# Moving the query convolution of a hybrid mLSTM/attention block from VectorE to GpSimd

## The chip, the cores and the metric

One Trainium2 chip, eight cores, each running the same program on its own inputs and exchanging nothing with the others. The metric is the device time of one execution in microseconds (us), that of the slowest core. In the profile PE is TensorE (PEld its weight loads), DVE is VectorE, ACT is ScalarE, POOL or Pool is GpSimd, SP the engine that issues the DMAs.

## The reference, cut to what matters

A decoder block on 1024 tokens of width 1024. Two branches start from one projection `z = u @ w_in`: an mLSTM with 4 heads of 128 and a latent attention with 8 heads. Two sigmoid gates (`gate_m`, `gate_a`, 1024 columns each) merge the branches, and a SwiGLU FFN follows.

```
def causal_conv(x, w, b):                      # M_CONV = 4 taps
    xp = pad(x, 3 rows of zeros in front)
    y = b
    for j in range(4): y = y + xp[:, j:j + S] * w[j]
    return y

u = rmsnorm(h, g_mix) * (1 + sc1) + sh1
z = u @ w_in
qm, km, vm, om, ipre, fpre, q_lat, kv_lat, kr_raw, gate_m, gate_a = split(z)
qk = silu(causal_conv(concat(qm, km), conv_w, conv_b))
qm, km = split(qk)
hm = mlstm(qm, km, ...); y_m = (sigmoid(om) * norm(hm)) @ w_branch_m
y = sigmoid(gate_m) * y_m + sigmoid(gate_a) * y_a
```

Here only the convolution of `qm` and its `silu`, and the work beside them, matter.

## The kernel before, in words

**Who does what.** Each core computes the output of 128 of the 1024 tokens (its own tile, the last of its rotated order) and, for the keys, values and latents, whatever the earlier tokens need. Queries, gates and everything behind them are computed for the own 128 tokens alone. Queries and keys lie transposed, features on partitions: `m.qt` is 128 partitions x 4 heads x 128 tokens, so the convolution runs along the free dimension, and its weight of a tap and head is one value per partition, `col(m, "conv_w", ...)`.

**Weights in two halves.** The weights come as panels of 128 x 1024 float32 (512 KB). Each is split in two: ACT writes the high half (`split_hi`, L169, a rounded copy in `m.whi`), DVE the low half (`split_lo`, L176, raw minus high, into `m.wlo`). The subtraction's two inputs and its output are all in SBUF. A product is then three matmuls (`product`, L191 to L193). `m.whi` and `m.wlo` have 4 slots, so the split of panel n waits until PE has used panel n-4 (`w_used`). The raw panels come through a ring of 8 buffers (`raw` and, in the first stage, `ada_raw`): SP issues the load of panel n+8 when the low half of panel n is written (`w_lo`).

**Stages.** The first, `stage_project`, ends with a barrier of all engines (the Block "project"); `stage_mix` and `stage_tail` follow in a second Block. Nothing of the second Block starts on any engine before every engine has come to the end of its list in the first.

**The end of the first stage**, around which the change is made. PE's order: four query panels (`P_QM`, banks 0 to 3), two panels of the attention's queries (`P_QL`), four of the output gate (`P_OM`), then 16 gate panels (`P_G`, called G0 to G15 here), six matmuls of 512 columns for each; from G8 on PE waits for `q_drained`, because banks 0 and 1 are used again.
DVE's list, L708 to L737: low halves of the `P_QM`, `P_QL` and `P_OM` panels; four products that copy the queries out of PSUM with a mask (L711, `q_drained`) into `qin`, a part of the tile `conv`; then, for each tap j of 4, the low half of G_j and four instructions of 128 x 128 (one per head): L718 for tap 0 (times weight, plus bias), L721 for the others (times weight, plus the sum so far); then the low halves of G4 to G15 in one row; then a wait for `ql_rms` and a few small instructions (L727 to L737).
ACT's list, L520 to L544: the high halves up to G3, `qlat` and its squares, the output gate's sigmoid, then for i from 0 to 3: the high halves of the next four gate panels (none for i = 3) and the sigmoid of 512 columns of gates as soon as their four panels are done (L544). For i = 2, ahead of that sigmoid, comes the `Silu` of the convolved queries (L542), which waits for the convolution (`conv_acc`, 5). Silu and Sigmoid each need a table load of ACT.
Pool's list: statistics and rotary angles early, then `latent_scale`, and last `query_scale` (L386 to L390): two instructions on one column that give `ql_rms`, for which DVE waits at L725.
The orders of the lists are written by hand, and each engine works its list strictly in order.

Of the kernel before, what the change touches and what calls it, by code (L numbers as in the profile page):

```python
# [8 lines left out]
ALU, ACT, AX = mybir.AluOpType, mybir.ActivationFunctionType, mybir.AxisListType  # L9
# [3 lines left out]
P = 128  # L13
# [7 lines left out]
MH, MD = 4, 128  # L21
MW = MH * MD
CONV = 4
# [9 lines left out]
HALO = P + CONV  # L33
# [13 lines left out]
P_KM, P_LV, P_V, P_QM, P_QL, P_OM, P_G, P_BM, P_BA, P_OUT, P_FI = 0, 4, 7, 11, 15, 17, 21, 37, 41, 45, 53  # L47
# [73 lines left out]
def col(m, name, n=0):  # L121
    return m.cols[:, COLS[name][0] + n:COLS[name][0] + n + 1]


def kn(ap, k):
    return ap.rearrange("p (k n) -> p k n", k=k)
# [45 lines left out]
def split_lo(dve, m, n):  # L172
    dve.wait_ge(m.w_hi, n + 1)
    if n >= SLOTS:
        dve.wait_ge(m.w_used, n - SLOTS + 1)
    dve.tensor_tensor(m.wlo[:, n % SLOTS, 0:width(n)], raw(m, n), m.whi[:, n % SLOTS, 0:width(n)],  # L176
                      ALU.subtract).then_inc(m.w_lo, 1)
# [18 lines left out]
def banks(m, n, w=BANK):  # L196
    return m.ps[:, n * BANK:n * BANK + w]
# [55 lines left out]
def stage_project(nc, m, io):  # L253
    with ExitStack() as ctx:
        alloc = lambda name, shape, dt=F32: ctx.enter_context(nc.sbuf_tensor(name, shape, dt))
        sem = lambda name: nc.alloc_semaphore(name)
        uhi, ulo = alloc("uhi", [P, KT, S], F32R), alloc("ulo", [P, KT, S], F32R)
        conv = alloc("conv", [P, 2, CONV + S])
# [22 lines left out]
        km_done, km_drained, conv_tap, conv_acc = (sem(n) for n in ("km_done", "km_drained", "conv_tap", "conv_acc"))  # L281
        km_copied = sem("km_copied")
        lat_done, lat_drained, v0_drained, v_done, v_drained = (sem(n) for n in ("lat_done", "lat_drained", "v0_drained", "v_done", "v_drained"))
        q_drained, z_drained = sem("q_drained"), sem("z_drained")
        g_ready, g_soft, lat_sq, lat_rms = sem("g_ready"), sem("g_soft"), sem("lat_sq"), sem("lat_rms")
        pos_ready, ang_ready, sin_ready = sem("pos_ready"), sem("ang_ready"), sem("sin_ready")
        ql_sq, ql_rms = sem("ql_sq"), sem("ql_rms")
# [61 lines left out]
        def _(pool):  # L349
            own = Count(pool, m.pool_own)  # L350
# [27 lines left out]
            def latent_scale():  # L378
                s = m.stat[:, 2 * NC:3 * NC]
                pool.wait_ge(lat_sq, NC)  # L380
                own.then(pool.tensor_scalar(s, s, 1.0 / KVR, EPS, ALU.mult, ALU.add))
                own.wait()
                pool.tensor_tensor(m.stat[:, 3 * NC:4 * NC], s, m.neghalf[:, 0:NC], ALU.pow).then_inc(lat_rms, 1)

            def query_scale():
                s = m.stat[:, 4 * NC:4 * NC + 1]  # L386
                pool.wait_ge(ql_sq, 1)
                own.then(pool.tensor_scalar(s, s, 1.0 / QR, EPS, ALU.mult, ALU.add))
                own.wait()
                pool.tensor_tensor(m.stat[:, 4 * NC + 1:4 * NC + 2], s, m.neghalf[:, 0:1], ALU.pow).then_inc(ql_rms, 1)  # L390

            pool.wait_ge(u_ready, KT + 2)
            pool.memset(m.vaug[:, :, :, MD:VA], 1.0).then_inc(ready, 1)
            latent_scale()
            query_scale()
            m.pool_steps = own.n

        @block.scalar
        def _(act):
            own = Count(act, act_own)  # L400
# [82 lines left out]
            def high(first, n):  # L483
                for p in range(first, first + n):
                    split_hi(act, m, p)
# [52 lines left out]
            for i in range(4):  # L538
                high(P_G + 4 * i + 4, 4 if i < 3 else 0)
                if i == 2:  # L540
                    act.wait_ge(conv_acc, 5)
                    act.activation(m.qt[:, :, :], m.qt[:, :, :], ACT.Silu)  # L542
                act.wait_ge(m.w_used, P_G + 4 * i + 4)
                act.activation(m.gsig[:, i * BANK:(i + 1) * BANK], banks(m, (6 + i) % 8), ACT.Sigmoid).then_inc(z_drained, 1)  # L544

        @block.vector
        def _(dve):
            own = Count(dve, m.dve_own, m.dve_steps)
# [36 lines left out]
            def low(first, n):  # L585
                for p in range(first, first + n):
                    split_lo(dve, m, p)
# [104 lines left out]
            for t in range(NC):  # L692
                dve.scalar_tensor_tensor(out=m.ckv[:, t, :], in0=m.lat[:, t, 0:KVR], scalar=m.stat[:, 3 * NC + t:3 * NC + t + 1],
                                         in1=m.rows[:, R_KV:R_KV + KVR], op0=ALU.mult, op1=ALU.mult)
# [14 lines left out]
            qin = kn(conv[:, 1, 0:MH * HALO], MH)  # L709
            for t in range(MH):  # L710
                dve.tensor_tensor(qin[:, t, :], banks(m, t, HALO), m.const[:, K_QVALID:K_QVALID + HALO], ALU.mult).then_inc(q_drained, 1)  # L711
            dve.wait_ge(q_drained, MH)
            for j in range(CONV):
                low(P_G + j, 1)
                for t in range(MH):
                    w = col(m, "conv_w", j * 2 * MH + t)
                    if j == 0:
                        own.then(dve.tensor_scalar(m.qt[:, t, :], qin[:, t, 1:1 + P], w, col(m, "conv_b", t), ALU.mult, ALU.add))  # L718
                    else:
                        dve.wait_ge(own.sem, own.n - MH + 1)  # L720
                        own.then(dve.scalar_tensor_tensor(out=m.qt[:, t, :], in0=qin[:, t, 1 + j:1 + j + P], scalar=w, in1=m.qt[:, t, :], op0=ALU.mult, op1=ALU.add))  # L721
            own.wait()
            dve.sem_inc(conv_acc, 1)
            low(P_G + CONV, P_BM - P_G - CONV)
            dve.wait_ge(ql_rms, 1)  # L725
            dve.wait_ge(z_drained, 2)
# [1 line left out]
                                     in1=m.rows[:, R_Q:R_Q + QR], op0=ALU.mult, op1=ALU.mult)  # L728
# [958 lines left out]
```

## Time and profile before

| | us |
|---|---|
| two timed runs | 401.41 and 403.88, median 402.65 |
| the profiled execution | 401.04 |
| its span on the slowest core (core 4) | 399.1 |
| spans of the eight cores | 395.3 to 399.1 |
| busy: PE, DVE, ACT, POOL | 359.2, 303.6, 254.6, 37.7 |

A span runs from the first to the last instruction of a core; 1.9 us of the profiled execution's time lie around it. Busy times add up an engine's instructions; Pool is busy 9% of the span.

### The profile page before, as it was taken

The numbers are of one execution on the slowest core, as the hardware profiler recorded it, in microseconds if no ns is written. First come the engines' busy times: TensorE is split into PE (matmuls) and PEld (weight loads), VectorE is DVE, ScalarE is ACT, GpSimd is POOL, SyncE is SP. The second block draws the span as 40 slices with busy tenths as digits, with TensorE's granted clock in tenths as the row PEclk, the third lists the DMA queues.
The fourth block names the chain that finished last, engine by engine and source line by source line (L and its number), as shares of the span: only waits on it lengthen the run. The fifth ranks groups of instructions, "written<-read, shape, count | busy, mean of one in ns | idle before, by whom it ended". The sixth has DMA issues, their size and how long they took to land.

```text
span 399.1 us, 5224 instructions; the slowest of 8 cores (395.3 to 399.1 us)
## 1 busy us (share of the span) xinstructions
PE 359.2 (90%) x1878; PEld 304.2 (76%) x1878; DVE 303.6 (76%) x443; ACT 254.6 (64%) x381; POOL 37.7 (9%) x46
## 2 busy tenths in 40 slices
PE   0477999999999999899999999988979999999992
PEld 0356778899999999587788798865858788887881
DVE  1477998888998436994854756649969999998884
ACT  3474666356553346878987733345869888787762
POOL 0139500000020000000012700100000000000000
PEclk9988999999999999999969999999989999999997
DMA  8999399999887936988200148919999999999951
GB/s 224 329 312 321 117 252 275 334 334 302 261 245 257 303 105 201 263 244 247 71 1 0 60 151 242 330 32 269 348 319 250 324 343 336 348 299 330 345 209 53
DMA packets 26636, 95.64 MB, mean 240 GB/s; under 512 B 2865, under 2 KB 2865, under 8 KB 26610
## 3 DMA queue, kind: packets, MB, share of 16 engines
q1 hardware_dynamic: 26610, 95.31, 75.7%
q8 instruction: 15, 0.25, 0.3%
q14 instruction: 11, 0.09, 0.1%
HBM read 94.77 MB, written 0.52 MB: 239 GB/s over the span
## 4 chain that ended last, share of the span: by engine, by line
issue 27%; PE 14%; DVE 5%; ACT 4%; DMA 2%; POOLq 0%; POOL 0%; DVEq 0%; ACTq 0%
DMA ada_late<-in_w_ada 2%; PE ps L191 2%; PE ps L192 2%; PE ps L1245 2%; PE ps L1226 2%; PE ps L193 2%; DVE wlo L176 1%; PE ps L203 1%; DVE ada_late L1079 1%; PE ps L1186 1%; ACT xraw L966 1%; PE ps L1214 1%; ACT prob L989 1%; ACT whi L169 1%; PE ps L1200 1%
## 5 line engine op out<-in xcount | busy, mean ns | idle before, releaser
L169 ACT ACTIVATE whi<-raw 128x1024 fp32r<-128x1024 f32 (+2 forms) x53 | 54.2, 1034 | 26.5 <-PE ps L193 15.8
L176 DVE TENSOR_TENSOR wlo<-raw,whi 128x1024 fp32r<-128x1024 f32 (+2 forms) x53 | 62.3, 1195 | 7.4 <-ACT whi L169 6.7
L176 DVE TENSOR_TENSOR wlo<-xraw,whi 128x1024 fp32r<-128x1024 f32 x54 | 64.8, 1221 | 4.0 <-ACT whi L169 3.7
L169 ACT ACTIVATE whi<-xraw 128x1024 fp32r<-128x1024 f32 x54 | 56.4, 1059 | 12.5 <-PE ps L193 9.4
L191 PE MATMUL ps<-whi,uhi 128*128 128x296 f32 (+3 forms) x176 | 59.1, 336 | 1.9 <-DVE wlo L176 1.9
L192 PE MATMUL ps<-wlo,uhi 128*128 128x296 f32 (+3 forms) x176 | 58.9, 335 | 0.0
L193 PE MATMUL ps<-whi,ulo 128*128 128x296 f32 (+3 forms) x176 | 58.8, 334 | 0.0
L191 PE MATMUL ps<-uhi,whi 128*128 128x512 f32 (+1 forms) x96 | 35.4, 368 | 3.0 <-DVE ulo L583 3.0
L191 PE MATMUL ps<-whi,u2hi 128*128 128x512 f32 x88 | 36.3, 413 | 1.7 <-DVE u2lo L1434 1.7
L191 PEld LDWEIGHTS ps<-whi,uhi 128*128 128x128 f32 x176 | 33.1, 188 | 5.1 <-DVE wlo L176 3.2
L311 DVE SCALAR_TENSOR_TENSOR ada_raw<-ada_raw,csil 128x1024 f32<-128x1024 f32 x28 | 33.3, 1227 | 4.4 <-DMA ada_raw<-in_w_ada 4.3
L192 PE MATMUL ps<-wlo,u2hi 128*128 128x512 f32 x88 | 35.6, 404 | 0.0
L193 PE MATMUL ps<-whi,u2lo 128*128 128x512 f32 x88 | 35.5, 403 | 0.0
L192 PE MATMUL ps<-ulo,whi 128*128 128x512 f32 (+1 forms) x96 | 35.0, 365 | 0.0
L193 PE MATMUL ps<-uhi,wlo 128*128 128x512 f32 (+1 forms) x96 | 34.9, 364 | 0.0
L193 PEld LDWEIGHTS ps<-whi,ulo 128*128 128x128 f32 x176 | 33.0, 188 | 1.8
L192 PEld LDWEIGHTS ps<-wlo,uhi 128*128 128x128 f32 x176 | 33.1, 188 | 1.6
L750 PE MATMUL ps<-const,arena 128*128 128x128 f32 x64 | 10.5, 332 | 18.7 <-DVE arena L562 15.8
L191 PEld LDWEIGHTS ps<-uhi,whi 128*128 128x128 f32 x96 | 18.8, 196 | 7.8 <-issue 3.2
L750 PEld LDWEIGHTS ps<-const,arena 128*128 128x128 f32 x64 | 9.2, 173 | 19.8 <-issue 18.5
L176 DVE TENSOR_TENSOR wlo<-ada_raw,whi 128x1024 fp32r<-128x1024 f32 x12 | 14.6, 1223 | 11.9 <-ACT whi L169 11.9
L191 PEld LDWEIGHTS ps<-whi,u2hi 128*128 128x128 f32 x88 | 16.9, 193 | 6.1 <-issue 1.9
(275 smaller groups left out, 720.4 us busy)
## 6 DMA issues: line engine op xcount, KB each, us to landing
xraw<-in_panels SPq DMA_DIRECT2D x54, 512.0 KB, 12.3
raw<-in_panels SPq DMA_DIRECT2D x46, 512.0 KB, 10.4
ada_raw<-in_w_ada SPq DMA_DIRECT2D x14, 1024.0 KB, 11.0
gsig<-in_w_ada SPq DMA_DIRECT2D x6, 1024.0 KB, 9.5
ada_raw<-in_panels SPq DMA_DIRECT2D x12, 512.0 KB, 5.1
arena<-in_x SPq DMA_DIRECT2D x4, 1024.0 KB, 13.7
ada_late<-in_w_ada SPq DMA_DIRECT2D x8, 512.0 KB, 5.8
raw<-in_panels SPq DMA_DIRECT2D x4, 384.0 KB, 15.5
```

Source lines behind the costliest of these rows:

```text
L169: act.activation(m.whi[:, n % SLOTS, 0:width(n)], raw(m, n), ACT.Copy).then_inc(m.w_hi, 1)
L176: dve.tensor_tensor(m.wlo[:, n % SLOTS, 0:width(n)], raw(m, n), m.whi[:, n % SLOTS, 0:width(n)], ALU.subtract).then_inc(m.w_lo, 1)
L191: pe.matmul(out, lhs[0], rhs[0], start=start, stop=False)
L192: pe.matmul(out, lhs[0], rhs[1], start=False, stop=False)
L193: return pe.matmul(out, lhs[1], rhs[0], start=False, stop=stop)
L203: mm = pe.matmul(banks(m, bank, D)[:, k * P:(k + 1) * P], m.gcol[:, i * KT + k:i * KT + k + 1].broadcast_to([P, P]), m.ident, start=True, ...
L311: ins = dve.scalar_tensor_tensor(out=w, in0=w, scalar=1.0, in1=csil[:, :], op0=ALU.mult, op1=ALU.mult, accum_out=m.ada[:, 2 * n + i:2 * n ...
L750: mm = pe.transpose(banks(m, XT_BANK[t], D)[:, k * P:(k + 1) * P], xs[:, t, k * P:(k + 1) * P], m.ident)
L966: ins = act.activation(dd[:, t % 4, h * P:(h + 1) * P], src[:, h * P:(h + 1) * P], ACT.Exp, bias=a_[:, t, h:h + 1])
L989: act.activation(prob[:, h % 2, :], banks(m, 2 * (h % 2), S), ACT.Exp, bias=nb[:, h:h + 1], scale=SCALE, accum_out=rs[:, h:h + 1]).then_in ...
L1226: mm = pe.matmul(banks(m, 6, 2 * P), m.ckv[:, t, :], pt[:, t, (g % 2) * 2 * P:(g % 2 + 1) * 2 * P], start=t == 0, stop=t == NC - 1)
L1245: mm = pe.matmul(banks(m, 6 + h // 2)[:, (h % 2) * 256:(h % 2) * 256 + VA], st[:, t, h * P:(h + 1) * P], m.vaug[:, t, h, :], start=t == 0, ...
```

## The change

The convolution of the queries goes from DVE's list to Pool's, between `latent_scale` and `query_scale`. For tap 0 Pool does four `tensor_scalar` (times weight, plus bias) straight into `m.qt`. For each further tap it does four `tensor_scalar` (times weight alone) into a scratch tile `qtap`, which lies in `m.oa`, and one `tensor_tensor` addition of 128 x 512 onto `m.qt`. Pool waits for its own work after each group of four and after each addition. DVE's list then has the low halves of G0 to G15 behind one another. ACT's Silu waits for a new semaphore, `q_conv`.

```diff
+        qtap = kn(m.oa[:, :], MH)
...
             latent_scale()
+            pool.wait_ge(q_drained, MH)
+            qin = kn(conv[:, 1, 0:MH * HALO], MH)
+            for j in range(CONV):
+                for t in range(MH):
+                    w = col(m, "conv_w", j * 2 * MH + t)
+                    if j == 0:
+                        own.then(pool.tensor_scalar(m.qt[:, t, :], qin[:, t, 1:1 + P], w, col(m, "conv_b", t), ALU.mult, ALU.add))
+                    else:
+                        own.then(pool.tensor_scalar(qtap[:, t, :], qin[:, t, 1 + j:1 + j + P], w, None, ALU.mult))
+                own.wait()
+                if j:
+                    own.then(pool.tensor_tensor(m.qt[:, :, :], m.qt[:, :, :], qtap, ALU.add))
+                    own.wait()
+            pool.sem_inc(q_conv, 1)
             query_scale()
...
                 if i == 2:
-                    act.wait_ge(conv_acc, 5)
+                    act.wait_ge(q_conv, 1)
                     act.activation(m.qt[:, :, :], m.qt[:, :, :], ACT.Silu)
...
             dve.wait_ge(q_drained, MH)
-            for j in range(CONV):
-                low(P_G + j, 1)
-                for t in range(MH):
-                    w = col(m, "conv_w", j * 2 * MH + t)
-                    if j == 0:
-                        own.then(dve.tensor_scalar(m.qt[:, t, :], qin[:, t, 1:1 + P], w, col(m, "conv_b", t), ALU.mult, ALU.add))
-                    else:
-                        dve.wait_ge(own.sem, own.n - MH + 1)
-                        own.then(dve.scalar_tensor_tensor(out=m.qt[:, t, :], in0=qin[:, t, 1 + j:1 + j + P], scalar=w, in1=m.qt[:, t, :], op0=ALU.mult, op1=ALU.add))
-            own.wait()
-            dve.sem_inc(conv_acc, 1)
+            low(P_G, CONV)
             low(P_G + CONV, P_BM - P_G - CONV)
```

## Rows read from the trace of the kernel before

**Rows 1.** Spans of the cores and their mean granted clock.
```profile
core 1: 397.7 us, clock 0.990
...
core 4: 399.1 us, clock 0.972
```

**Rows 2.** Waits of core 4 from 150 to 187 us: in total, times, longest.
```profile
PE ps L191 <- DVE wlo L176: 1.9, 3, 0.8
```

**Rows 3.** PE's timeline on core 4: start us, duration us, then what, [idle before].
```profile
160.81 0.39 PE L191 MATMUL ps<-whi,uhi 128*128 128x512 f32 x1
...
168.95 0.51 PE L191 MATMUL ps<-whi,uhi 128*128 128x512 f32 x1 [0.84 <-DVE wlo L176]
169.29 0.39 PE L192 MATMUL ps<-wlo,uhi 128*128 128x512 f32 x1
...
185.62 0.39 PE L193 MATMUL ps<-whi,ulo 128*128 128x512 f32 x1
```

**Rows 4.** ACT's timeline on core 4, at the end of the first stage.
```profile
163.94 3.15 ACT L169 ACTIVATE whi<-raw 128x1024 fp32r<-128x1024 f32 x3
...
181.59 1.28 ACT L542 ACT_TABLE_LOAD   x1
...
184.82 0.60 ACT L544 ACTIVATE gsig<-ps 128x512 f32<-128x512 f32 x1
186.05 0.60 ACT L544 ACTIVATE gsig<-ps 128x512 f32<-128x512 f32 x1 [0.63 <-PE ps L193]
```

**Rows 5.** DVE's timeline on core 4, the same stretch.
```profile
157.71 0.89 DVE L711 TENSOR_TENSOR conv<-ps,const 128x132 f32<-128x132 f32 x4
158.64 1.22 DVE L176 TENSOR_TENSOR wlo<-ada_raw,whi 128x1024 fp32r<-128x1024 f32 x1
159.78 1.11 DVE L718 TENSOR_SCALAR qt<-conv,cols 128x128 f32<-128x128 f32 x4
...
161.94 1.14 DVE L721 SCALAR_TENSOR_TENSOR qt<-conv,cols,qt 128x128 f32<-128x128 f32 x4
...
182.75 0.48 DVE L727 SCALAR_TENSOR_TENSOR qlat<-qlat,stat,sq_rows 128x256 f32<-128x256 f32 x1
...
184.10 0.16 DVE L737 TENSOR_TENSOR gcol<-ada,cols 128x8 f32<-128x8 f32 x1
```

**Rows 6.** Pool's timeline on core 4: products, a statistic, and a two-input product of 512 columns.
```profile
32.11 0.30 POOL L368 TENSOR_SCALAR turns<-ang 128x128 f32<-128x128 f32 x1
32.50 1.29 POOL L369 TENSOR_SCALAR turns<-ang 128x128 f32<-128x128 f32 x1
...
160.23 0.20 POOL L388 TENSOR_SCALAR stat<-stat 128x1 f32<-128x1 f32 x1 [46.52 <-ACT sq_rows L533]
160.51 0.56 POOL L390 TENSOR_TENSOR stat<-stat,neghalf 128x1 f32<-128x1 f32 x1
207.35 1.27 POOL L912 TENSOR_TENSOR xraw<-xraw 128x512 f32<-128x512 f32 x1 [46.28 <-ACT xraw L966]
```

**Rows 7.** DVE and Pool on core 4, two-input instructions of both at once.
```profile
223.90 1.81 DVE L1079 SCALAR_TENSOR_TENSOR ada_late<-ada_late,csil 128x1024 f32<-128x1024 f32 x1
...
225.64 2.28 DVE L1079 SCALAR_TENSOR_TENSOR ada_late<-ada_late,csil 128x1024 f32<-128x1024 f32 x1
...
223.36 3.48 POOL L912 TENSOR_TENSOR xraw<-xraw 128x512 f32<-128x512 f32 x2 [1.38 <-ACT xraw L966]
```

**Rows 8.** A low half against a one-input Pool instruction: core 4, then core 0.
```profile
43.89 1.31 DVE L176 TENSOR_TENSOR wlo<-raw,whi 128x1024 fp32r<-128x1024 f32 x1
...
43.31 1.06 POOL L375 TENSOR_SCALAR ang<-ang 128x128 f32<-128x128 f32 x1
...
43.10 1.77 DVE L176 TENSOR_TENSOR wlo<-raw,whi 128x1024 fp32r<-128x1024 f32 x1
...
43.87 1.39 POOL L375 TENSOR_SCALAR ang<-ang 128x128 f32<-128x128 f32 x1
```

**Rows 9.** Busy time by stretch on core 4 (PE, PEld, DVE, ACT, POOL), clock, DMA share, GB/s.
```profile
32.00:34.00 2.00, 0.00 (x0) 0.00 (x0) 1.89 (x5) 1.79 (x3) 1.75 (x4) 1.00 0.99 322
...
36.00:38.00 2.00, 2.00 (x11) 1.90 (x10) 0.21 (x1) 1.03 (x1) 1.75 (x4) 0.50 1.03 336
```

**Rows 10.** The panel loads (L162) of core 4, 140 to 195 us.
```profile
DMA to landing us min/median/max: 3.6/5.5/6.7
```

More of the change, by code:

```diff
@@ L283, in stage_project @@
         lat_done, lat_drained, v0_drained, v_done, v_drained = (sem(n) for n in ("lat_done", "lat_drained", "v0_drained", "v_done", "v_drained"))
-        q_drained, z_drained = sem("q_drained"), sem("z_drained")
+        q_drained, z_drained, q_conv = sem("q_drained"), sem("z_drained"), sem("q_conv")
+        qtap = kn(m.oa[:, :], MH)
         g_ready, g_soft, lat_sq, lat_rms = sem("g_ready"), sem("g_soft"), sem("lat_sq"), sem("lat_rms")
```

## The prediction

> **What bounds the kernel now.** I looked first at the spans of the cores [rows 1]: they lie within 1%, the slowest with the lowest mean clock, so one core can be read for all; I take core 4. The diff touches one place, the end of the first stage, so the next view is that of the waits in this stretch: PE waits three times for a low half of DVE, 1.9 us in all [rows 2], and for nothing else that DVE could give. PE's timeline says what these waits cost. From the second matmul of G4 to the last of G15 there are 70 steps in 16.33 us, 0.2333 us each, so a panel of six takes 1.40 us [rows 3]. G0 begins at 160.81; without a wait G15's last matmul, 95 steps on, would begin at 182.97. It begins at 185.62: the three waits with their restarts cost PE 2.65 us. DVE's timeline shows why: a low half takes 1.14 us from start to start, and behind each of the first four stands a group of convolution instructions of 1.11 to 1.14 us [rows 5], 2.2 us a panel where PE wants one per 1.40.
>
> Last, what ends the stage. ACT's last instruction, the sigmoid of the last gate bank, waits for PE and runs from 186.05 to 186.65; the one before it is through the table load for Silu at 181.59, Silu, a table load back, and a sigmoid at 184.82 [rows 4]. So PE ends the stage now, and ACT's chain of Silu is 0.6 us behind it: it is the next late thing.
>
> **What the change takes away.** Sixteen DVE instructions, 4 x 1.14 = 4.6 us. They reach the path only through PE's three waits: 2.65 us of it; the rest becomes idle time of DVE. If nothing else came, G1's low half would be written at about 161.1 (needed at 162.21), and G4's, whose high half ACT begins at 163.94 [rows 4] and ends 1.05 later at 165.0, at about 166.2 (needed at 166.41). PE would run through.
>
> **What it adds: Pool's list.** 16 products of 128 x 128, 3 additions of 128 x 512, and the two statistics behind them. The queries are out of PSUM at 158.60 [rows 5], so Pool starts there. What each costs alone: the addition is a two-input operation of the shape of L912, 1.27 us; a product has 0.30 us at the least and 1.29 us at the most in rows of its shape [rows 6]. None of these takes its factor from a column in SBUF, as the new ones do; that is not shown. With 0.08 us between two instructions (the gap of the two statistics, 160.43 to 160.51 [rows 6]) Pool alone would need 4 x 0.38 + 12 x 0.5 + 3 x 1.35 = 11.6 us and be done by about 171.
>
> But it is not alone. DVE now does nothing but subtractions with two SBUF inputs, and the rows of such instructions beside Pool say what happens. Where Pool's L912 meets DVE's two-input L1079 (1024 columns, like a low half), the two go in turn: DVE's end at 225.71 and 227.92, 2.21 us apart, where back to back it is 1.14; so a two-input instruction of Pool of 512 columns puts 1.07 us into DVE's stream. Pool's pair takes 3.48 where 2 x 1.27 would do [rows 7]. For a one-input product the price is smaller: on core 4 a low half that meets Pool's L375 takes 1.31, 0.09 more than alone, and goes on while Pool's still runs (to 44.37); on core 0 the L375 that was issued during a low half (to 44.87) ends at 45.26, 0.39 behind it [rows 8].
>
> The Trainium skill's "SBUF — State Buffer", section "Who interferes with whom", has a rule that speaks against this change: a DVE instruction with two SBUF inputs contends with a GpSimd instruction that reads SBUF, and the second blocks for the whole of the first. For additions the rows agree (1.07 us); for products they show 0.09 on DVE's side, not a whole product. By the rule taken whole the products would cost DVE as the additions do; that is the second rival.
>
> **The ledger.** From this follows the pattern: whenever a low half ends, Pool's waiting instruction goes in; then the next low half; so one Pool instruction for one low half, at 1.14 + 0.10 = 1.24 us with a product, 2.21 with an addition. Up to G3 DVE has time left. Between G3's low half (to about 163.6) and G4's (from 165.0, since ACT's table load delays its high half) Pool gets two products in at a stretch: six products done when G4's low half ends at 166.25. From there on: 11 low halves to G15 at 1.14 = 12.54, with 9 products at 0.10 = 0.90 and 2 additions at 1.07 = 2.14 between them: G15's low half is written at 181.83. Then Pool's last product ends 0.39 later, and behind a gap of 0.08 its last addition takes 1.27: the convolution is ready at 183.57. PE needs G15 at 160.81 + 15 x 1.40 = 181.81, so it is late by some 0.1 to 0.5 us at one or two panels and ends near 183.7, 2.2 us earlier than before.
>
> But ACT may begin Silu's table load only at 183.6, where it began at 181.59. From that table load to the start of the following sigmoid it is 3.23 us [rows 4], so 186.85; the last sigmoid follows 0.57 later, at 187.4, and ends at 188.0. Before it was 186.65: **the stage ends 1.35 us later**. What is queued behind ACT's wait is exactly this: two sigmoids, two table loads, and the barrier. Pool's `query_scale` now stands behind the convolution; it takes 0.20 + 0.08 + 0.56 us, so `ql_rms` comes at 184.5, and DVE's list from L727 on (from 182.75 to 184.26 before [rows 5], 1.5 us) ends near 186, hidden under ACT. Cover for it is 2 us.
>
> **Edits I cost at nothing.** SP's loads: each is issued when a low half eight panels earlier is written and lands after 6.7 us at the most [rows 10]. G15's load is issued with G7's low half at about 171, so it lands by 177.7; ACT wants it when G11 has been used, about 178. The cover is 0.3 us at the worst landing; at the median of 5.5 it is 1.5. The scratch tile is written again only in the next stage. `sem_inc` and the waits of Pool for itself are in the 0.08.
>
> **The sum.** Against the profiled execution: 401.04 + 1.35 = 402.4 us. The median of the runs shown is 402.65, 1.6 above that execution, and from there the same sum is 404.0. I take the middle of the two bases, 403.2 us.
>
> What of the clock: PE will idle from 183.8 to the barrier at about 188.3. The profile shows such an idle stretch at 32 to 34 us at the full granted clock, and half clock (the 1.2 GHz level) at 36 to 38 [rows 9]. A dip behind the barrier would fall into work that ACT paces at its start; what such dips cost in a whole span is bounded by zero and by 399.1 - 397.7 = 1.4 us, the difference of core 4 (clock 0.972) to core 1 (0.990) [rows 1]. I take zero, as ACT paces that work, and keep 1.4 for the range.
>
> **The rivals.**
> *Pool is not in anybody's way.* If the new products and additions do not meet the low halves as these rows have it, Pool is done at about 171, ACT's chain is hidden again, PE's 2.65 us are won whole and the stage ends at 184.0: 398.4 on the profiled base, 400.0 on the median's. For it: Pool has 21 us for 11.6 us of work. Against it: rows 7 and 8, on the very instruction L176. Chance 0.15.
> *A draw.* If additions hold DVE for less, or if Pool gets two products in where PE's pace leaves DVE idle (1.40 - 1.24 = 0.16 us a panel), the convolution is ready near 181.7 and the stage ends within 0.7 us of before: 400.4 to 401.7 on the one base, 402 to 403.3 on the other. Chance 0.20.
> *Slower: a product holds DVE for all of its 0.39 us.* Then the 9 products of the ledger cost 9 x 0.39 = 3.51 in place of 0.90: G15's low half at 184.4, the convolution at 186.2, the stage's end at 186.2 + 3.23 + 0.57 + 0.60 = 190.6, 3.95 later than before: 405.0, or 406.6 on the median's base. It decides as soon as a low half with a product costs more than PE's 1.40, that is above 0.26 us of hold. For it: the skill's rule, and that a factor from SBUF is one more read. Against it: the 1.31 of rows 8. Chance 0.17. Its extreme is a product that lasts as the longest row, 1.29 us [rows 6]: then it misses the turn behind each low half, 16 x 1.37 + 3 x 1.35 = 26 us of Pool alone plus its waits, the convolution near 190 and some 8 us lost, just over 2%. Chance 0.03.
>
> **Chances and range.** Forecast (slower by 0.7 to 2.5 us) 0.45, the others as said. A measurement of this kernel tells 2% (8 us) from no change; nearly all of these cases lie within it. Faster by over 2% has 0.01, since 2.65 us is all that there is to win; slower by over 2% has 0.04; within 2% 0.95. The range goes from the first rival on the median's base, rounded down to 399.8, to the third one's, 406.6; the clock's 1.4 us on top of the forecast lies inside.
>
> **What would show it.** Right: on Pool 16 products and 3 additions that reach from 158.6 to beyond 182, mostly issued in one low half and ended just behind it; two or three low halves of some 2.2 us, the others 1.2 to 1.35; PE's last gate matmul 2 us earlier than 185.62; ACT idle before the Silu table load, with Pool as releaser; the stage's end at about 188. Wrong: Pool done before 175, with low halves of 1.22 throughout; or products that last over 0.6 us behind a low half; or PE still waiting for low halves at every panel; or a half-clock stretch right behind the barrier that the chain of waits goes through.

## The result and the profile after

The changed kernel takes 406.85 us (median; the kernel before has 402.6 in the same comparison), a ratio of 1.0107 with a 95% interval of 1.0072 to 1.0143: 4.3 us slower, just outside the range that was given, 399.8 to 406.6. In some executions of every version some cores ran at a lowered clock throughout the later stages; the ratios leave those executions out, and "undisturbed" below means a single core whose mean clock in an execution was above 0.955.

To compare places I count from the moment at which the queries are drained (the end of DVE's `qin` group), on every core. "The barrier" is the first instruction of ACT in the second Block, "the first maximum" the first `mx` of DVE in the attention, the next point at which the engines wait for one another.

| us, eight cores of the profiled execution | before | after |
|---|---|---|
| last gate matmul begins | 27.0 | 24.4 (seven cores), 25.6 (one) |
| the convolution ends on Pool | | 27.8 to 28.0 |
| Silu begins | 24.3 | 27.9 to 28.1 |
| the barrier | 28.3 | 31.2 to 31.4 |
| from the barrier to ACT's copy of the rotary keys (`krt`) | 2.88 (all eight) | 5.0 to 5.4 |
| from the barrier to the first maximum | 21.7 (six cores), 22.5, 24.1 | 23.8 to 25.5 |
| from the first maximum to the end of the span | 187.5 to 188.4 | 187.4 to 188.3 |

Pool's timeline of the changed kernel on its slowest core (start, duration, instruction), the queries being drained at 160.06:

```profile
160.18 5.86 POOL L402 TENSOR_SCALAR qt<-conv,cols 128x128 f32<-128x128 f32 x4 [44.62 <-DVE conv L726]
166.14 7.81 POOL L404 TENSOR_SCALAR oa<-conv,cols 128x128 f32<-128x128 f32 x4
174.03 1.91 POOL L407 TENSOR_TENSOR qt<-qt,oa 128x512 f32<-128x512 f32 x1
176.04 6.77 POOL L404 TENSOR_SCALAR oa<-conv,cols 128x128 f32<-128x128 f32 x4
182.90 1.29 POOL L407 TENSOR_TENSOR qt<-qt,oa 128x512 f32<-128x512 f32 x1
184.28 2.34 POOL L404 TENSOR_SCALAR oa<-conv,cols 128x128 f32<-128x128 f32 x4
186.71 1.26 POOL L407 TENSOR_TENSOR qt<-qt,oa 128x512 f32<-128x512 f32 x1
```

Four products of one tap take 7.81 us beside DVE's low halves and 2.34 us once DVE has none left. The view of that line says how long single ones are (min/median/max in ns):

```profile
L404 POOL TENSOR_SCALAR oa<-conv,cols x12: 598/970/2512, 166.1 to 186.0; 128x128 f32<-128x128 f32 x12
```

2.51 us is two low halves and a bit. Not every product takes that long: of the 16, seven that met two low halves took 2.38 to 2.52 us, one that met only the last low half 1.33, and eight that ran while DVE stood or had finished 0.44 to 0.61. The products of tap 0 read two columns (weight and bias), and the two of them that met low halves took 2.52 and 2.49 us, no more than those with one column. DVE, on the other hand, is hardly hurt. Its timeline of the same stretch, beside [rows 5]:

```profile
160.09 4.85 DVE L176 TENSOR_TENSOR wlo<-ada_raw,whi 128x1024 fp32r<-128x1024 f32 x4
166.47 4.73 DVE L176 TENSOR_TENSOR wlo<-raw,whi 128x1024 fp32r<-128x1024 f32 x4 [1.53 <-ACT whi L169]
171.12 5.91 DVE L176 TENSOR_TENSOR wlo<-ada_raw,whi 128x1024 fp32r<-128x1024 f32 x4
176.96 4.80 DVE L176 TENSOR_TENSOR wlo<-raw,whi 128x1024 fp32r<-128x1024 f32 x4
```

Four low halves take 4.7 to 4.9 us (four at 1.14, with 0.08 for the last end, would be 4.64); only the group from 171.12 has lost 1.1 us, to one addition; the other two additions came after DVE's last low half. On this core PE has no wait for a low half left, against the 1.9 us of [rows 2] before. What waits is ACT, whose rows answer to [rows 4]:

```profile
179.32 1.06 ACT L169 ACTIVATE whi<-raw 128x1024 fp32r<-128x1024 f32 x1 [0.34 <-PE ps L193]
180.40 1.28 ACT L557 ACT_TABLE_LOAD   x1
188.05 0.63 ACT L557 ACTIVATE qt<-qt 128x512 f32<-128x512 f32 x1 [6.37 <-POOLq L409]
188.68 1.28 ACT L559 ACT_TABLE_LOAD   x1
189.98 1.08 ACT L559 ACTIVATE gsig<-ps 128x512 f32<-128x512 f32 x2
```

The table load goes ahead of the wait; Silu itself stands 6.37 us for Pool's `q_conv`. Both last sigmoids then follow back to back and end the stage at 191.06, 31.0 us after the drained queries. The last low half is written at 181.76, so it is the convolution that ends the stage. PE's last gate matmul began at 184.42, so it idles 6.55 us at the barrier:

```profile
PE ps L1137 <- PEq L254: 6.5, 1, 6.5
```

And behind the barrier (at 191.34) its clock has fallen. The stretches behind the barrier, first those of core 4 before the change (its barrier is at 186.93), then those of the changed kernel's core 5 (busy time of PE, PEld, DVE, ACT, POOL; then granted clock, DMA share, GB/s):

```profile
186.90:188.90 2.00, 1.95 (x18) 1.95 (x19) 0.00 (x0) 1.93 (x4) 0.00 (x0) 1.00 0.73 227
188.90:190.90 2.00, 2.00 (x21) 1.93 (x19) 1.70 (x6) 1.98 (x5) 0.00 (x0) 1.00 1.00 195
...
185.00:191.00 6.00, 0.00 (x0) 0.00 (x0) 1.49 (x6) 2.94 (x4) 3.66 (x6) 0.69 0.22 90
191.00:193.00 2.00, 1.63 (x8) 1.66 (x9) 0.00 (x0) 1.62 (x4) 0.00 (x0) 0.50 0.30 90
193.00:195.00 2.00, 2.00 (x11) 1.89 (x10) 0.60 (x1) 0.97 (x2) 0.00 (x0) 0.50 1.03 375
```

Before, ACT and PE were both busy nearly all the time there; now ACT waits (busy 0.97 of 2 us). The same eight matmuls of PE and the copy that follows them on ACT, before and after, show for what:

```profile
188.74 1.04 PE L1143 MATMUL ps<-const,lat 128*32 128x128 f32 x8
189.81 2.05 ACT L928 ACTIVATE krt<-ps 32x1024 fp32r<-32x1024 f32 x2
...
194.80 1.92 PE L1148 MATMUL ps<-const,lat 128*32 128x128 f32 x8
196.76 2.05 ACT L933 ACTIVATE krt<-ps 32x1024 fp32r<-32x1024 f32 x2 [1.26 <-PE ps L1148]
```

So two things were lost: 3.0 us ahead of the barrier, and behind it at least 2.1 (23.8 against 21.7 to the first maximum, and the `krt` copy 2.1 to 2.5 us later). Nothing is given back behind the first maximum. The eight cores of the two profiles average 396.9 and 402.1 us, 5.2 more: 3.0 ahead of the barrier, 2.6 from there to the first maximum (a later dip of the clock, which falls on some cores of both kernels, is in that), and -0.3 in all the rest. The time of an execution rose by less, 4.3, because it is that of the slowest core, and in the kernel before the slowest core stands further above the average: by 2.3 and 2.7 us in the executions behind the ratios of f5 and g4 below, against 2.05 in the changed kernel. That is 0.3 to 0.6 of the 0.9 us between 5.2 and 4.3; the rest is not traced.

### The profile page after: what moved, and what is told of

Same layout as the page of the kernel before. It is cut to its first block, busy times and chain, and to the rows that moved or that the text cites. A ratio compares the mean times of both kernels' runs of the same rounds, so it can differ in the third digit from the quotient of the medians.

```text
span 405.0 us, 5227 instructions; the slowest of 8 cores (400.7 to 405.0 us)
## 1 busy us (share of the span) xinstructions
PE 358.9 (89%) x1878; PEld 304.8 (75%) x1878; DVE 299.6 (74%) x427; ACT 254.3 (63%) x381; POOL 64.1 (16%) x65
## 4 chain that ended last, share of the span: by engine, by line
issue 27%; PE 15%; ACT 4%; DVE 3%; DMA 3%; POOLq 0%; POOL 0%; ACTq 0%; DVEq 0%
DMA ada_late<-in_w_ada 3%; PE ps L191 2%; PE ps L1250 2%; PE ps L1231 2%; PE ps L193 2%; PE ps L192 2%; PE ps L1155 1%; DVE wlo L176 1%; PE ps L203 1%; DVE ada_late L1084 1%; ACT whi L169 1%; ACT xraw L971 1%; PE ps L1219 1%; PE ps L1165 1%; ACT prob L994 1%
## 5 line engine op out<-in xcount | busy, mean ns | idle before, releaser
L176 DVE TENSOR_TENSOR wlo<-ada_raw,whi 128x1024 fp32r<-128x1024 f32 x12 | 15.5, 1319 | 12.4 <-ACT whi L169 12.2
L1323 POOL TENSOR_TENSOR tail_var<-tail_var,neghalf 128x1 f32<-128x1 f32 x2 | 1.1, 556 | 141.2 <-DVE tail_var L1429 141.2
```

## The experiments

Three questions: why a product of Pool takes two low halves, what the removal from DVE alone is worth, and what the late barrier costs. Chips differ: the chip of e1 to e4 granted 0.81 to 0.84 of the clock in the gate panels on every core of the four profiles, where PE then needs 1.5 to 1.6 us a panel in place of 1.40 (the recorded texts say 1.7); the kernel before took 425.1 us on it.

**e1_numbers: the products without their factor column.** This leaves out the convolution's true weights.

```diff
-  pool.tensor_scalar(m.qt[:, t, :], qin[...], w, col(m, "conv_b", t), ALU.mult, ALU.add)
+  pool.tensor_scalar(m.qt[:, t, :], qin[...], 0.5, 0.25, ALU.mult, ALU.add)
...
-  pool.tensor_scalar(qtap[:, t, :], qin[...], w, None, ALU.mult)
+  pool.tensor_scalar(qtap[:, t, :], qin[...], 0.5, None, ALU.mult)
```

> The changed kernel, but Pool's 16 products take their weight and bias as numbers in the instruction, not from a column in SBUF (so the convolution has other weights). Theory A, the product is turned away twice because it reads its factor and then its data through the port that DVE's low halves use: each product now fits behind one low half, 4 products take about 5 us beside low halves in place of 7 to 8, a product alone falls from 0.60 to about 0.53 or less, and the convolution ends 23 to 25 us after the queries are drained (27.9 in the changed kernel). Theory B, Pool's next instruction always comes too late for the turn behind the next low half, whatever it reads: 4 products keep 7 to 8 us and the convolution ends at 27 to 28 us.

The convolution ended 23.6 to 25.1 us after the drained queries; with columns, in e3 on the same chip, it was 28.1 to 28.7. That speaks for theory A, but low halves come at PE's slower pace on this chip, which leaves Pool more room, so f1 below does the same on a faster one beside the changed kernel.

**e2_psum_lows: low halves with one input in PSUM.** The low halves of the 16 gate panels are not those of the weights here.

```diff
-            low(P_G, CONV)
-            low(P_G + CONV, P_BM - P_G - CONV)
+            for n in range(P_G, P_BM):
+                dve.wait_ge(m.w_hi, n + 1)
+                dve.wait_ge(m.w_used, n - SLOTS + 1)
+                dve.tensor_tensor(m.wlo[:, n % SLOTS, :], banks(m, 2, PW), m.whi[:, n % SLOTS, :], ALU.subtract).then_inc(m.w_lo, 1)
```

> The changed kernel, but the low halves of the 16 gate panels subtract the high half from two banks of PSUM in place of the raw panel in SBUF (so these low halves are not those of the weights). Theory, the delay of the convolution comes only from DVE's two SBUF inputs: Pool now runs as if alone, 16 products of 0.6 and 3 additions of 1.27 with their gaps, 13 to 15 us from the drained queries to the end of the convolution in place of 27.9; PE ends the stage, its end lies 25.5 to 26 us after the drained queries (31.3 changed, 28.3 before), no half clock behind the barrier, and the time is 2 to 3 us below the kernel before. Rival, Pool is slow by itself on these instructions (or its waits are): the convolution keeps 25 us and more.

The convolution took 13.3 us on all eight cores. The rows of Pool and of these low halves (min/median/max in ns):

```profile
L404 POOL TENSOR_SCALAR oa<-conv,cols x12: 598/603/610, 171.8 to 181.1; 128x128 f32<-128x128 f32 x12
...
L731 DVE TENSOR_TENSOR wlo<-ps,whi x16: 1216/1224/1226, 169.8 to 192.7; 128x1024 fp32r<-128x1024 f32 x16
```

Every product takes 0.60 us, and 16 low halves of the same size and number run beside them at 1.22 us: neither holds the other up. With the changed kernel's low halves, in e3 on the same chip, it took 28.1 to 28.7; the 15 us between come from the second SBUF input of the low halves. The ratio was 0.9948 (0.9913 to 0.9984), 2.2 us; the barrier, expected at 26 us, came at 27.9 to 28.9, since PE at 0.81 clock sets that place.

**f1_numbers beside f0_changed, on a chip with the full clock in the gate panels.** f0 is the changed kernel itself, f1 the edit of e1.

> The changed kernel once more, unaltered, as the yardstick for the others of this call, since the first call's chip granted 0.81 of the clock in the gate panels where the profiles of before and of the change have 1.00. Theory: on a chip with the full clock 1.008 to 1.013 of the kernel before, the convolution ending 27.9 us after the drained queries and the barrier 31.3 after them; on a chip with 0.81 in the gate panels PE needs 1.7 us a panel and hides nearly the whole loss, 1.000 to 1.008. Rival: the loss is the same on both.

> The products with numbers in place of columns again (the convolution has other weights), now beside the changed kernel on the same chip. Theory A (two turns for the factor and the data): the convolution ends 3 us or more before that of f0_changed on the same cores, at 23 to 25 us after the drained queries where f0 has 27.9, and the time is 2 to 4 us below f0. Theory B (a late request, whatever it reads): within 1 us of f0's end.

In f0 the convolution ended at 27.9 and the barrier stood at 31.3 on all cores, as in the profile after. None of its six executions (421.3 to 435.1 us) was free of disturbed cores, so the expected ratio was not tested; its eight undisturbed core spans average 402.7 us, those of the kernel before on the same chip 397.0. With numbers the convolution ended at 24.35 on all cores, 3.6 us earlier, and the barrier stood at 27.7. The line of the products in f1:

```profile
L404 POOL TENSOR_SCALAR oa<-conv x12: 530/1260/1387, 165.0 to 180.8; 128x128 f32<-128x128 f32 x12
```

The median is 1.26 us, one low half and a turn behind it, where a product with a column reached 2.51. Alone it is 0.53 against 0.60. So a product with a factor from SBUF can be held up twice, one with a number once, as theory A says, and theory B falls. That it is the reading of the factor which waits for the first low half, and that of the data for the second, fits these times but is not seen in them. Undisturbed cores of f1 average 397.2 us, 5.5 below f0 and level with the kernel before; the 3.6 us of the barrier and the clock behind it (PE idles 2.2 us there in place of 6.5, and five of the eight cores keep the full clock) are both in that.

**g1_wide_column and g2_wide_number: one product of 512 columns a tap.** All heads have the weights of one head, or a number.

```diff
-                for t in range(MH):
-                    ... pool.tensor_scalar(qtap[:, t, :], qin[:, t, 1 + j:1 + j + P], w, None, ALU.mult)
+                ... pool.tensor_scalar(qtap, qin[:, :, 1 + j:1 + j + P], w, None, ALU.mult)
```

> The changed kernel, but Pool does one product of 128 x 512 a tap in place of four of 128 x 128, all heads with the weights of the first (so the convolution of three heads is another); the factor is still a column in SBUF. Theory A (a turn for the factor and a turn for the data, per instruction and not per element): 4 products at two low halves each and 3 additions at one each, 11 turns of 1.2 to 1.4 us, some 12 to 16 us from the drained queries to the end of the convolution (27.9 in the changed kernel), each product about 2.5 us or more; Silu is hidden, PE ends the stage and the barrier comes about 26 us after the drained queries. Rival, the port's time goes by elements: the convolution keeps over 20 us.

> As g1_wide_column, but with numbers in place of the columns (the convolution has other weights). Theory A: each product now has one turn, about 1.3 us or a little more for its 512 columns, and the convolution ends 3 to 5 us earlier than in g1_wide_column, 9 to 12 us after the drained queries. Theory B (late requests whatever is read): the same end as g1_wide_column within 1 us.

The convolution ended at 18.7 and 13.2 us, later than expected in both, as I had taken the wide product for hardly longer than the narrow one. Their product lines:

```profile
L403 POOL TENSOR_SCALAR oa<-conv,cols x3: 3471/3481/3485, 162.1 to 172.9; 128x512 f32<-128x512 f32 x3
```

```profile
L403 POOL TENSOR_SCALAR oa<-conv x3: 2343/2349/2362, 160.9 to 168.5; 128x512 f32<-128x512 f32 x3
```

The difference is 1.13 us a product, at four times the columns: again about the price of one low half for the column. So the column's price goes by instruction, not by element, and fewer, wider products beside such a DVE shorten the convolution by 9 us. It brings no time: the barrier, expected at 26, was at 28.0 in g1 and 28.1 in g2, nearly where it was before, and undisturbed cores average 397.4 and 397.3 us, where the kernel before has 397.6 on that chip. Pool's gain was DVE's loss: a low half beside a wide product took 1.63 us, beside an addition 2.3, all three additions now fell among low halves, and PE waited for low halves 1.6 us in g1 and 1.2 in g2.

**e4_no_conv and g4_no_conv: the removal alone.** The convolution of the queries is left out; Pool fills `m.qt` with a number.

> The changed kernel without the convolution: Pool only fills the tile of the queries with a number (what is left out: all 19 instructions of the convolution of the queries). It shows what the removal from DVE is worth alone. Theory, PE's three waits of 2.65 us are on the path: the barrier comes 25.6 us after the drained queries (28.3 before) and the time is 2 to 3 us below the kernel before, ratio 0.993 to 0.995. Rival, the time won is given back behind the barrier (loads, or the clock): the barrier comes earlier but the ratio is 0.998 or more.

> The kernel without the convolution of the queries (Pool fills their tile with a number) once more, on a chip whose clock is full in the gate panels; on the first one PE needed 1.7 us a panel there. Theory: the barrier 25.6 to 26 us after the drained queries, ratio 0.992 to 0.996. Rival: what is won ahead of the barrier is lost behind it, ratio 0.998 or more.

e4, on the chip with 0.81 clock: ratio 0.9951 (0.9920 to 0.9982), barrier at 27.9 to 28.9, not at the expected 25.6, as PE's clock sets it there. g4, with the full clock: barrier at 25.7 to 25.8, ratio 0.9964 (0.9929 to 0.9998), undisturbed cores 394.9 us against 397.6 of before. The 2.65 us are there and stay, though the ratio of g4 alone only just leaves out 1 and lies a little above the expected range.

**e3_pe_busy, f3_pe_busy7 and g3_pe_busy7: PE kept at work until the barrier.** 14 and then 7 useless products behind the last gate panel.

```diff
                     own_columns((6 + i) % 8, P_G + 4 * i + j, ...)
+            pe.wait_ge(q_drained, MH)
+            idle_products(pe, m, 2, 7)
```

> The changed kernel, but PE does 14 products without use (6 us) into a drained bank behind the last gate panel, so that it doesn't idle until the barrier. Theory, some 2 us of the loss come from the half clock that PE has behind the barrier after 6.5 us of idling: the granted clock stays 1.00 in the 10 us behind the barrier, from the barrier to the first maximum of the scores it takes 21.7 us again (23.8 to 25.5 in the changed kernel), and the time is 1.5 to 2.5 us below the changed kernel's, so 2 to 3 above the kernel before. Rival, the clock costs nothing there since ACT sets the pace: the stretch keeps 24 us, or the same time is lost in another way, and the time stays at 1.010 to 1.011 of the kernel before.

> The changed kernel with 7 useless products of PE behind the gate panels; in the first trial 14 of them took some 13 us and moved the barrier itself, 0.9 us each, so 7 fill 6 to 6.3 of the 6.5 us idle. Theory: the barrier stays where f0_changed has it (within 0.3 us), the granted clock behind it stays at its level of before, the stretch from the barrier to the first maximum falls by 2 us against f0, and so does the time. Rival: the stretch doesn't fall, as ACT sets its pace, or the clock falls all the same a little later: the time stays within 0.7 us of f0.

> The changed kernel with 7 useless products of PE between its last gate panel and the barrier once more, because on the last chip one half of the cores had a lowered clock from the start in most executions of the changed kernels, so that the time could not be read, though the undisturbed cores showed 21.7 to 24.2 us from the barrier to the first maximum in place of 23.8 to 25.5. Theory: the time is 2 to 3 us below the changed kernel's 1.0107, so 1.003 to 1.006 of the kernel before. Rival: the clock is not on the path, 1.009 to 1.012.

e3 was mis-sized: the barrier came at 39 to 41, from 14 products of 0.9 us where I had counted on 0.43 (the trace shows 28 matmuls in 12.25 us, two to a product); 1.025 (1.019 to 1.031) says only that. With 7 the barrier stayed at 31.3 (31.6 on four of the sixteen cores), and the clock was full for 7 us behind it on all sixteen. On core 3 of f3, whose barrier stood at 187.88:

```profile
187.88:189.88 2.00, 1.97 (x18) 1.98 (x19) 0.00 (x0) 1.96 (x4) 0.00 (x0) 1.00 0.45 152
189.88:191.88 2.00, 2.00 (x20) 1.93 (x19) 1.72 (x6) 1.98 (x5) 0.00 (x0) 1.00 0.94 360
```

On all eight cores of f3 the `krt` copy began 2.89 us behind the barrier, as in the kernel before (2.88), where the changed kernel has 5.0 to 5.4. Core 3 needed 21.7 us to the first maximum, as before the change, and 397.1 us in all; the three other undisturbed ones 22.6, 22.5 and 24.2. On f3's chip undisturbed cores average 397.0 us before the change (122 spans), 402.7 with it (8) and 400.0 in f3 (18): of the 5.7 us, 2.7 go with the clock and 3.0, the delay of the barrier, stay. In g3, on another chip, the mean of six is 401.6. But the time did not follow: 1.0452 and 1.0447, where g3's theory had 1.003 to 1.006 and its rival 1.009 to 1.012, because in nine of ten executions at least half of the cores had a lowered mean clock (near 0.91); in the profiles it is 0.81 on these cores from 7 to 9 us behind the barrier on. The clock's share on an undisturbed core is about as the theory had it, and the remedy is no gain for the kernel.

**h1_late_barrier: a late barrier without Pool.** The kernel before, with four useless copies of ACT behind its last sigmoid, and h0, the changed kernel, beside it.

```diff
+            for _ in range(4):
+                own.then(act.activation(m.oa[:, :], m.const[:, 0:BANK], ACT.Copy))
+                own.wait()
```

> The changed kernel again, as the yardstick of this call. On a chip with the full clock: 1.008 to 1.013 of the kernel before, the barrier 31.3 us after the drained queries, and 23.8 to 25.5 us from the barrier to the first maximum of the scores.

> The kernel before, with DVE's convolution as it was, but ACT does four copies without use (about 2.8 us) behind its last sigmoid, so that the barrier comes late and PE idles for 3.7 us instead of 0.9, with no work of Pool beside DVE. Theory, a late barrier costs its own delay and the clock on top: barrier at 31 to 31.3 after the drained queries, granted clock 0.50 for some us behind it, 23.5 us or more from the barrier to the first maximum (21.7 before on cores without a later dip), and the time 4 to 5.5 us above the kernel before, ratio 1.010 to 1.014. Rival, a late barrier costs its delay alone: the stretch stays at 21.7 and the ratio is 1.006 to 1.008.

The times don't decide (the kernel before itself had one undisturbed execution of seven on this chip, 401.8 us), so neither expected ratio can be compared. The places do: h0 again has the convolution's end at 27.9 and the barrier at 31.3. In h1 the barrier came at 31.0, 2.7 us late, and on its two undisturbed cores the first maximum 24.3 and 25.0 us behind it, against 21.7 to 22.5 for seven of eight cores before. The `krt` copy began 4.5 to 5.4 us behind the barrier on all eight cores. Core 7, with its barrier at 187.94:

```profile
187.94:189.94 2.00, 1.97 (x10) 2.00 (x11) 0.00 (x0) 1.56 (x3) 0.00 (x0) 0.50 0.52 152
189.94:191.94 2.00, 2.00 (x11) 1.81 (x10) 0.78 (x2) 1.31 (x3) 0.00 (x0) 0.50 0.95 360
```

The same half clock, ACT busy 1.56 and 1.31 us where it had 1.96 and 1.98 above, and no instruction of Pool in the stage's end. The clock's loss is a price of the late barrier, not of Pool's contention.

**h2_pe_busy3: a smaller filler.** Three useless products that wait for `q_conv`.

> The changed kernel with 3 useless products of PE that wait for the end of Pool's convolution (2.6 us, between 28 and 30.6 us after the drained queries; the barrier is at 31.3). It asks whether less filler than the 7 products gives back the time without the lowered clock of the later stages that half or all of the cores had with 7. Theory, the fall of the clock is caused by the idling ahead and only where it falls in time counts: with PE at work before the barrier part of the half clock falls into the filler, the stretch to the first maximum is 22 to 23.5 us and the time 1 to 2 us below the changed kernel's. Rival: no change against it, within 0.7 us.

The filler came too late to do what it was for: PE had idled 3.3 us when it began, the clock had fallen to half on five of the eight cores, and the barrier itself moved to 31.3 to 33.8; 22.4 to 24.9 us followed it. From the drained queries to the first maximum that makes 54.1 to 57.8 us, against 55.9 to 59.1 in h0. No core of either profile was undisturbed, and the times (421.7 us, h0 421.6) show no gain; whether a smaller filler is worth anything stays open.

**f5_spread: the same 16 instructions on DVE, one behind each low half.** The kernel before with its convolution spread; nothing is left out.

```diff
-            for j in range(CONV):
-                low(P_G + j, 1)
-                for t in range(MH): ... (j, t)
+            for n, count in enumerate((1, 1, 1, 5, 1, 1, 1, 1, 1, 1, 1, 1, 0, 0, 0, 0)):
+                low(P_G + n, 1)
+                ... the next `count` instructions (j, t) of the convolution
+                if n == 12: own.wait(); dve.sem_inc(conv_acc, 1)
```

> The kernel before with the convolution left on DVE, but its 16 instructions spread: 1 behind each low half from G0 to G11 but 5 behind G3, where DVE waits for ACT's table load anyway. Theory: it takes the 2.65 us of PE's waits and pays nothing to Pool: on a chip with the full clock PE runs through the gate panels at 1.40 to 1.42 each, Silu is hidden, the barrier comes 25.6 to 26 us after the drained queries, and the time is 1.5 to 3 us below the kernel before (0.993 to 0.997); on a chip with 0.81 of the clock 0 to 1 us below. Rival: what is won ahead of the barrier is lost behind it, ratio 0.999 to 1.003 on the full clock.

Ratio 0.9951 (0.9929 to 0.9972): the executions behind it average 399.2 us, those of the kernel before 401.1. In the gate panels PE's matmuls wait for no low half, only its weight loads do, 0.9 us in four pieces; the barrier is at 26.0 on all cores, 2.4 us earlier than before, and Silu is hidden again. The pattern, with ACT's table load covered by five convolution instructions:

```profile
163.82 0.35 DVE L719 TENSOR_SCALAR qt<-conv,cols 128x128 f32<-128x128 f32 x1
164.08 1.14 DVE L722 SCALAR_TENSOR_TENSOR qt<-conv,cols,qt 128x128 f32<-128x128 f32 x4
165.13 1.23 DVE L176 TENSOR_TENSOR wlo<-raw,whi 128x1024 fp32r<-128x1024 f32 x1
166.26 0.35 DVE L722 SCALAR_TENSOR_TENSOR qt<-conv,cols,qt 128x128 f32<-128x128 f32 x1
166.53 1.23 DVE L176 TENSOR_TENSOR wlo<-raw,whi 128x1024 fp32r<-128x1024 f32 x1
```

A low half with one convolution instruction is 1.40 us from start to start, PE's own pace. It beats both kernels. Undisturbed cores average 395.0 us, 2.0 less than those of the kernel before on that chip; leaving the convolution out brought 2.7 (g4).

## Why the prediction was wrong, and where it was right

The sign was right, and so was the path: Pool and the low halves hold each other up, the convolution ends late, and ACT's Silu chain carries that to the barrier. The price of a product on Pool and the price of the clock were wrong. The forecast was 403.2 us, 0.6 above the median before (1.35 above the profiled execution), and 4.3 came.

1. *PE's waits, 2.65 us, go away.* Right: the last gate matmul begins 24.4 us after the drained queries in place of 27.0, and g4 and f5 show the gain in the time where nothing takes it back.
2. *Pool and DVE's two-input low halves go in turn; an addition costs DVE 1.07 us, a product 0.09 to 0.10.* Right, e2 by its absence. The Trainium skill's "SBUF — State Buffer", section "Who interferes with whom", says that a DVE instruction with two SBUF inputs contends with a GpSimd instruction that reads SBUF, and one with at most one SBUF input, outside DVE's 2-port modes, does not; the traces agree: products took up to 2.51 us beside the one kind of low half and 0.60 beside the other. On DVE's side a narrow product cost about the 0.09 of [rows 8] (1.31 us in place of 1.22), not its whole length.
3. *One Pool instruction for one low half.* **This is the step that failed first.** It held for numbers (1.26 us a product in f1) and not for products with a column: one that met low halves lost two of them, 2.5 us. The prediction had written that no row showed a factor from a column, and had bounded a product at 1.29 us by rows without one; an extreme in which a product misses the turn behind each low half had a chance of 0.03. The ledger had the convolution's end 24.97 us after the drained queries; numbers gave 24.35, columns 27.9. As fewer Pool instructions went in, DVE was ahead of the ledger: its last low half was written 21.7 us after the drained queries, not 23.2, and only one addition fell among the low halves, not two. The estimate of 11.6 us for Pool alone was low too: with nothing in its way, in e2, it took 13.3. The draw and the first rival (Pool in nobody's way) fell with this, and so did the slower rival, in which a product holds DVE for all of its 0.39 us: DVE lost 0.09. That rival's 406.6 us lies closest to the 406.85 measured, but by a mechanism that did not occur; the nearness is luck.
4. *The table load for Silu stands behind the wait.* Wrong, to the other side: it ran at 180.40, 7.6 us ahead of Silu, which took its 1.28 us off ACT's chain. The stage's end came 31.0 us after the drained queries, where 29.4 was forecast: 2.94 us of Pool more, 1.28 of ACT less.
5. *The clock behind the barrier costs nothing.* **The second step that failed**, and 2.1 to 2.7 us. The dip was foreseen from [rows 9] and priced at zero since ACT paced that stretch. But PE had no slack there either (busy 1.95 and 2.00 of 2 us before): at half clock its first matmuls take nearly twice as long, and ACT waits for them. The late barrier without any Pool work in h1 shows the same loss (24.3 and 25.0 us in place of 21.7); the equally late barrier with PE kept busy in f3 does not (`krt` at 2.89), and its undisturbed spans are 2.7 us shorter.

Steps 3 and 4 together put the barrier 1.6 us later than the 1.35 of the forecast, and step 5 adds at least 2.1: about 5.1 us on a core, where the two profiles show 5.2. That the time rose by only 4.3 lies for the most part with the slowest core, as told above. Two of the prediction's own signs of being wrong came: products that last over 0.6 us behind a low half, and a half-clock stretch right behind the barrier that the chain goes through.

The later dip of the clock (0.8 to 2.4 us on two cores before, on four after) is part of the scatter of the slowest core; it is on five of eight cores in f5 too, whose barrier is early. What decides on which cores it falls stays open, and so does what lowers the clock of whole cores in the later stages, which took from f3 and g3 what the filler had won.

## What to carry to other kernels

When an elementwise job is moved to an engine that shares a resource with the busy one, price it by turns, not by its own duration: count how many of the neighbour's instructions each of its own waits for (here two with a factor in SBUF, one with a number), and multiply by their length. Fewer and wider instructions lower that count, but they lengthen the neighbour's (1.63 us in place of 1.31 here); the better answer here was to leave the work where it was and to cut it into pieces that fit the neighbour's slack (0.26 us a panel). And before a stage's end is moved later than the last matmul, look at what the idle TensorE does to its clock behind it, and at whether TensorE has slack in the work that follows.

## What was not expected of the hardware

- A Pool product of 128 x 128 with its factor in an SBUF column took 2.51 us beside back-to-back two-input DVE instructions, with a number 1.26; alone 0.60 and 0.53. At 512 elements a partition the difference was 1.13 us (3.48 and 2.35). With two columns, in tap 0, it was 2.52 and 2.49 us.
- On DVE's side a two-input low half beside a Pool product of 128 x 128 took 1.31 us in place of 1.22, beside one of 128 x 512 1.63, beside an addition of 128 x 512 2.2 to 2.35.
- ACT's table load ran 7.6 us ahead of the activation that it served, while that one waited for a semaphore.
- With the barrier 2.7 to 3 us later PE's granted clock was 0.50 (the 1.2 GHz level) for 4.4 to 6.5 us behind the barrier in the changed kernel and for 5.3 and 5.6 on the undisturbed cores of h1, after PE had idled for 3.6 to 6.6 us. Before, with 0.9 us of idling at that barrier, it was 1.00 there on all eight cores; in f1, with 2.2 us, it was on five of eight, and three had 0.50 for 3.4 to 6.7 us.
